# Per-head bias and decay rows spread over the partitions by TensorE products instead of broadcast transfers through DRAM

**Trace summary.** The page is one execution under the profiler, slowest core; times in us unless marked ns, Lnnn a source line. Parts: engine busy times, 40 slices in busy tenths (PEclk is TensorE's granted clock), DMA queues, the critical chain, the costliest instruction groups (busy, mean ns, idle before and its releaser), DMA issues.

```text
span 3412.5 us, 68322 instructions
## 1 busy us (share of the span) xinstructions
PE 3305.5 (97%) x24762; PEld 2944.2 (86%) x24762; DVE 2563.3 (75%) x4467; ACT 1605.2 (47%) x2548; POOL 130.2 (4%) x148
## 2 busy tenths in 40 slices
PE   9999999999999999988888999999999999999998
PEld 7888788888888777767777899899999999999998
DVE  8766686777768777766665688877777787777776
ACT  5445644444444655433334423454554545454543
POOL 1000000000000000000000001100001010101000
PEclk9999999999999999999999999999999999999999
DMA  7545455555555544420003545788878887878764
GB/s 252 172 157 169 149 185 174 193 177 194 178 193 179 167 157 144 140 81 13 6 28 106 176 152 185 246 284 269 286 265 296 276 322 265 306 252 320 244 222 160
DMA packets 176879, 660.45 MB, mean 194 GB/s; under 512 B 20185, under 2 KB 28521, under 8 KB 168049
## 3 DMA queue, kind: packets, MB, share of 16 engines
q1 hardware_dynamic: 159744, 559.15, 49.1%
q0 software_dynamic: 16944, 99.15, 8.1%
q10 hardware_dynamic: 32, 0.02, 0.0%
HBM read 642.18 MB, written 17.07 MB: 193 GB/s over the span
## 4 chain that ended last, share of the span: by engine, by line
PE 86%; DVE 8%; ACT 2%; issue 1%; DMA 1%; ACTq 0%; DVEq 0%; SPq 0%
PE bank L614 50%; PE bank L616 25%; PE bank L986 5%; PE bank L1289 2%; DVE hot_row L3088 2%; DVE w_lo L2106 1%; DMA raw<-in_v_tab 1%; DVE hot_col L3083 1%; ACT w_hi L1374 1%; DVE proj L2730 1%; PE bank L957 0%; PE bank L931 0%; PE bank L788 0%; PE bank L997 0%; PE bank L944 0%
## 5 line engine op out<-in xcount | busy, mean ns | idle before, releaser
L614 PE MATMUL bank<-h_two,w_hi 128*128 128x512 f32 (+1 forms) x5360 | 1818.6, 390 | 12.2 <-DVE h_two L2188 7.6
L616 PE MATMUL bank<-h_two,w_lo 128*128 128x256 f32 (+1 forms) x5360 | 1465.6, 273 | 0.0
L2106 DVE TENSOR_TENSOR w_lo<-raw,w_hi 128x1024 fp32r<-128x1024 f32 (+1 forms) x1054 | 1226.5, 1182 | 220.3 <-ACT w_hi L1374 218.4
L1374 ACT ACTIVATE w_hi<-raw 128x1024 fp32r<-128x1024 f32 (+1 forms) x1054 | 1043.3, 1022 | 451.3 <-PE bank L616 247.1
L614 PEld LDWEIGHTS bank<-h_two,w_hi 128*128 128x128 f32 x5360 | 1006.0, 188 | 200.3 <-issue 16.1
L616 PEld LDWEIGHTS bank<-h_two,w_lo 128*128 128x128 f32 x5360 | 1015.7, 190 | 1.1 <-issue 1.0
L614 PE MATMUL bank<-p_two,w_hi 128*128 128x448 f32 x1792 | 568.3, 376 | 1.4 <-DVE acc L2147 1.3
L616 PE MATMUL bank<-p_two,w_lo 128*128 128x224 f32 x1792 | 475.9, 266 | 0.0
L614 PEld LDWEIGHTS bank<-p_two,w_hi 128*128 128x128 f32 x1792 | 336.2, 188 | 33.3 <-DVE w_lo L2106 2.2
L616 PEld LDWEIGHTS bank<-p_two,w_lo 128*128 128x128 f32 x1792 | 342.3, 191 | 0.0
L1383 ACT ACTIVATE stage<-bank 128x256 f32<-128x256 f32 (+1 forms) x242 | 89.4, 369 | 399.3 <-PE bank L616 397.3
(11 more groups left out here) (422 smaller groups left out, 3222.8 us busy)
## 6 DMA issues: line engine op xcount, KB each, us to landing
raw<-in_u_tab SPq DMA_DIRECT2D x256, 512.0 KB, 5.1
raw<-in_v_tab SPq DMA_DIRECT2D x256, 512.0 KB, 5.3
raw<-in_w_up SPq DMA_DIRECT2D x176, 512.0 KB, 4.3
raw<-in_w_in SPq DMA_DIRECT2D x174, 512.0 KB, 3.8
raw<-in_w_out SPq DMA_DIRECT2D x64, 512.0 KB, 4.3
raw<-in_w_down SPq DMA_DIRECT2D x64, 512.0 KB, 3.5
raw<-in_w_pq SPq DMA_DIRECT2D x32, 512.0 KB, 4.8
gates<-g_stage POOLq DMA_DIRECT2D x14, 896.0 KB, 6.4
```

Of the source, the lines that this page charges most:

```text
L614: first = nc.tensor.matmul(o[:, 0:2 * width].rearrange("p (a t) -> p a t", a=2), wh, pair[:, :, 0:width], start=(k == 0), stop=False)
L616: last = nc.tensor.matmul(o[:, width:2 * width], wl, pair[:, 0, 0:width], start=False, stop=(k == nk - 1))
L1374: nc.scalar.activation(w_hi[c % 2][:, at:end], raw[c % 2][:, at:end], ACT.Copy).then_inc(hi_done, 1)
L2106: nc.vector.tensor_tensor(w_lo[c % 2][:, at:end], raw[c % 2][:, at:end], w_hi[c % 2][:, at:end].bitcast(F32), ALU.subtract).then_inc(lo_do ...
```

**Starting point.**

| what | value |
|---|---|
| median of 3 runs | 3414.51 us (3414.28 to 3415.36) |
| the profiled execution: its own time, span | 3414.28 us, 3412.5 us |
| granted TensorE clock, mean | 0.995 |
| busy: PE, PEld | 3305.5 us (97%), 2944.2 us (86%) |
| busy: DVE, ACT, POOL | 2563.3 us (75%), 1605.2 us (47%), 130.2 us (4%) |
| chain that ended last, by engine | PE 86%, DVE 8%, ACT 2%, issue 1%, DMA 1% |

**Reference program.**

```
proj = rms_norm(x) @ w_in                       # q, k, v, z, xbc, dt_raw
# attention, 8 heads of 128, all 256 tokens in one block
lg = q_h @ k_h.T * scale + rel_bias[t5_bucket(i - j), h];  lg = where(i >= j, lg, NEG)
attn_h = softmax(lg) @ v_h
# state-space part, 16 heads of 64, 2 groups; the kernel takes all 256 tokens as one segment
dt   = softplus(dt_raw + dt_bias)
acs  = cumsum(dt * -exp(a_log))                 # one row of 256 sums a head
decay[l, s] = exp(acs[l] - acs[s]) for l >= s
y_h  = (C @ B.T * decay_h) @ (x_h * dt_h) + d_skip * x_h
x    = x + rms_norm(concat(attn, ssm) @ w_out)  # then a gated FFN, then the second block
```

**Modification.** TensorE now makes each head's bias row and each head's running sums in all 128 partitions at once, with one column of the small operand repeated 128 times as the stationary matrix. For the bias that is one 128x512 product a head, after chunks 2 to 9; ScalarE copies each to `toep`, and GpSimd's queue stores it to DRAM, from which it is read back skewed as before. For the running sums it is a pair of products of 256 and 128 columns a head, after chunks 16 to 31, into one half of PSUM bank 5, where `segments` reads them. The product of 8x512, the rows' product of 16x256, their copies, the stores of both, and the broadcast transfers are gone.

```diff
-        bias_row = sb("bias_row", [P, 512], at=part)
-        acs_row = sb("acs_row", [P, 512], at=part)
+        toep = [sb(f"toep{j}", [P, 512], at=part) for j in range(2)]
...
-            def bias_rows():
-                pe.wait_ge(relb_loaded, 16)
-                pe.wait_ge(pool_set, 2)
-                nc.tensor.matmul(bank[3][0:HEADS1, :], relb[0:33, :], cst[0:33, C_BUCKET:C_BUCKET + 512],
-                                 start=True, stop=True).then_inc(toep_done, 1)
+            def toeplitz(h):
+                if h == 0:
+                    pe.wait_ge(relb_loaded, 16)
+                    pe.wait_ge(pool_set, 2)
+                if h >= 2:
+                    pe.wait_ge(toep_copied, h - 1)
+                nc.tensor.matmul(bank[3 + h % 2][:], relb[0:33, h:h + 1].to_broadcast([33, P]),
+                                 cst[0:33, C_BUCKET:C_BUCKET + 512], start=True, stop=True).then_inc(toep_done, 1)
...
                 if h == 0:
-                    pe.wait_ge(toep_copied, 1)
+                    pe.wait_ge(toep_copied, HEADS1)
...
-                nc.tensor.matmul(bank[5][:, 48:64], causal[:, 0:P], dta[:, 16:32], start=False, stop=True)
-                rows = bank[5][0:SSM_H, T:2 * T]
-                nc.tensor.matmul(rows, dta[:, 0:16], causal, start=True, stop=False)
-                nc.tensor.matmul(rows[:, P:T], dta[:, 16:32], causal[:, 0:P], start=False, stop=True
-                                 ).then_inc(acs_done, 1)
+                nc.tensor.matmul(bank[5][:, 48:64], causal[:, 0:P], dta[:, 16:32], start=False,
+                                 stop=True).then_inc(acs_done, 1)
...
+            def acs_rows(h):
+
+                if h == 0:
+                    pe.wait_ge(dt_step, 13)
+                else:
+                    pe.wait_ge(seg_done, h)
+                at = T * (h % 2)
+                nc.tensor.matmul(bank[5][:, at:at + T], dta[:, h:h + 1].to_broadcast([P, P]), causal,
+                                 start=True, stop=False)
+                nc.tensor.matmul(bank[5][:, at + P:at + T], dta[:, 16 + h:17 + h].to_broadcast([P, P]),
+                                 causal[:, 0:P], start=False, stop=True).then_inc(acsb_done, 1)
...
-                if n == 2:
-                    bias_rows()
+                if 2 <= n < 2 + HEADS1:
+                    toeplitz(n - 2)
...
+                if 0 <= n - SSM_AT < SSM_H:
+                    acs_rows(n - SSM_AT)
...
-            def bias_rows_copy():
-                act.wait_ge(toep_done, 1)
-                nc.scalar.activation(bias_row[0:HEADS1, :], bank[3][0:HEADS1, :], ACT.Copy).then_inc(toep_copied, 1)
+            def toep_copy(h):
+                act.wait_ge(toep_done, h + 1)
+                if h >= 2:
+                    act.wait_ge(toep_out[h % 2], 16 * (h // 2))
+                nc.scalar.activation(toep[h % 2][:], bank[3 + h % 2][:], ACT.Copy).then_inc(toep_copied, 1)
...
-                if n == 2:
-                    bias_rows_copy()
+                if 2 <= n < 2 + HEADS1:
+                    toep_copy(n - 2)
...
-                if n == 6:
-                    act.wait_ge(acs_rows, 1)
-                    act.dma_start(acs_d.rearrange("a (h t) -> (a h) t", t=T), acs_row[0:SSM_H, 0:T]
-                                  ).then_inc(acs_stored, 16)
...
-            pool.wait_ge(toep_copied, 1)
-            pool.dma_start(bias_d, bias_row[0:HEADS1, :]).then_inc(toep_out[0], 16)
-            pool.wait_ge(toep_out[0], 16)
             for h in range(HEADS1):
 
-                pool.dma_start(toep_d[h:h + 1, 0:P * 512].rearrange("a (p n) -> a p n", n=512),
-                               bias_d[h:h + 1, :].unsqueeze(1).to_broadcast([1, P, 512])
+                pool.wait_ge(toep_copied, h + 1)
+                pool.dma_start(toep_d[h:h + 1, 0:P * 512].rearrange("a (p n) -> (a p) n", n=512), toep[h % 2][:]
                                ).then_inc(toep_out[h % 2], 16)
...
-            pool.wait_ge(acs_stored, 32)
-            for q in range(4):
-                if q >= 2:
-                    pool.wait_ge(seg_done, 4 * q - 4)
-                pool.dma_start(quad[q % 2][:].rearrange("p h t -> p (h t)"),
-                               acs_d[0:1, 4 * T * q:4 * T * (q + 1)].to_broadcast([P, 4 * T])
-                               ).then_inc(acs_loaded[q % 2], 16)
...
             def segments(h):
-                if h % 4 == 0:
-                    dve.wait_ge(acs_loaded[h // 4 % 2], 16 * (HEADS1 // 2 + 2 - h // 4 % 2 + h // 8))
+                dve.wait_ge(acsb_done, h + 1)
                 if h >= 2:
                     dve.wait_ge(mt_done, h - 1)
-                b = quad[h // 4 % 2][:, h % 4, :]
+                b = bank[5][:, T * (h % 2):T * (h % 2) + T]
...
-                    nc.vector.tensor_copy(acs_row[0:SSM_H, 0:T], bank[5][0:SSM_H, T:2 * T]).then_inc(acs_rows, 1)
```

More of the change, by code:

```diff
@@ L400, in build @@
         bank = [ctx.enter_context(nc.psum_tensor(f"bank{j}", [P, 512], F32)) for j in range(8)]
-        bias_d = nc.dram_tensor("bias_rows", (HEADS1, 512), F32, kind="Internal").ap()
-        acs_d = nc.dram_tensor("acs", (1, SSM_H * T), F32, kind="Internal").ap()
         toep_d = nc.dram_tensor("toeplitz", (HEADS1, P * 512 + 512), F32, kind="Internal").ap()
@@ L430, in build @@
         cb_done, cb_masked = sem("cb_done"), sem("cb_masked")
-        acs_rows, seg_done, decay_done, mt_done, y_done, y_read, y_gated = (
-            sem("acs_rows"), sem("seg_done"), sem("decay_done"), sem("mt_done"), sem("y_done"),
+        acsb_done, seg_done, decay_done, mt_done, y_done, y_read, y_gated = (
+            sem("acsb_done"), sem("seg_done"), sem("decay_done"), sem("mt_done"), sem("y_done"),
             sem("y_read"), sem("y_gated"))
@@ L474, in build @@
         HEAD_KK, GN_SQ, GN_SUM = 5, 14, 6
-        acs_stored, acs_loaded = s_x[0], toep_out
         weighed, h_raw_done = mix_hi, dt_act
@@ L2020, in _ @@
             nc.gpsimd.memset(relb[32:33, :], NEG).then_inc(pool_set, 1)
-            pool.wait_ge(toep_copied, 1)
-            pool.dma_start(bias_d, bias_row[0:HEADS1, :]).then_inc(toep_out[0], 16)
-            pool.wait_ge(toep_out[0], 16)
             for h in range(HEADS1):
-                pool.dma_start(toep_d[h:h + 1, 0:P * 512].rearrange("a (p n) -> a p n", n=512),
-                               bias_d[h:h + 1, :].unsqueeze(1).to_broadcast([1, P, 512])
+                pool.wait_ge(toep_copied, h + 1)
+                pool.dma_start(toep_d[h:h + 1, 0:P * 512].rearrange("a (p n) -> (a p) n", n=512), toep[h % 2][:]
                                ).then_inc(toep_out[h % 2], 16)
             for j in range(2):
-                pool.wait_ge(toep_out[j], 16 * (HEADS1 // 2 + 1 - j))
+                pool.wait_ge(toep_out[j], 16 * (HEADS1 // 2))
             for h in range(HEADS1):
```

**Forecast.** TensorE was taken to bound the stage, so its added products less those removed, 11.7 + 7.2 - 0.9 - 0.7 = 17.3 us, lengthen the whole time to a forecast 3431.8 us, range 3427 to 3437.

**Effect.** New time over old: 1.0057, so slower.

The changed kernel takes 3434.85 us, the median of 4 runs (3428.19 to 3437.03), against 3414.94 us for the kernel before in 4 runs beside it (3414.28 to 3416.93): a ratio of 1.0057, 95% interval 1.0043 to 1.0070, so it is slower, by about half a per cent. Over 39 runs of the changed kernel the median is 3434.73 us (3426.42 to 3443.79). The profiled execution took 3434.73 us, with a span of 3432.9 us, 20.4 us more than before.

The account below looks back on a forecast made before the run.

Parts of the forecast that it names:

- TensorE bounds the stage: Up to 330 us TensorE waits once on another engine after the input landed, 1.7 us; work between chunks moves the end fully.
- The bias products at 0.9 us each: Between chunks on TensorE: eight products of 512 columns add 7.2 us; the one taken away returns 0.9 us.
- The decay pairs at 0.73 us each: Between chunks on TensorE: sixteen fp32 pairs of 256 and 128 columns add 11.7 us; the old pair returns about 0.7.
- The net of 17.3 us: TensorE's added time in the stage: 11.7 + 7.2 - 0.9 - 0.7 = 17.3 us.
- the removed transfers bring nothing back: Stores and broadcast loads through DRAM end no wait of TensorE, so nothing was counted for their removal.
- ScalarE's copies and VectorE's reads from PSUM cost nothing: Eight copies instead of one, and segments from PSUM: after the needed split or with a chunk's slack, nothing counted.
- The bias loads: Begin some seven chunks later, still ahead of the first logits; a late one would only lengthen the time.

**Why the prediction was right in the time, and where two of its terms missed.**

The main cause of the added time is TensorE's own time for the added products. The stretch of the first projection that holds them grew by 18.1 us (244.2 to 262.3), and the kernel before, with the same net products added and read by nobody, has the same 262.3 us and took 3432.31 us.

- That TensorE bounds the stage, so that work between its chunks moves the end by its whole length: right. Its waits up to 330 us stayed at two, the input and one of 1.5 us for a weight half. With the products cut to 16 columns for all but two heads, and all else of the change kept, the stretch fell from 262.3 to 250.7 us.
- The bias products at 0.9 us each, 7.2 us less the 0.9 of the old one, net 6.3 us: too small. The change of the bias alone lengthened the stretch by 8.5 us. The duration was taken from the busy time of the old product less a guess at its pipeline's tail; in its place a product of 512 columns takes 1.06 us, and where it stands alone between two chunks the steps into and out of it make 1.26 us of that. The seven added places cost 1.20 to 1.26 us each, and the first product, which stands where the old one stood, 1.06 instead of 0.95: 8.7 us in all, near the 8.5 measured.
- The decay pairs at 0.73 us each, 11.7 us less the 0.7 of the old pair, net 11.0 us: too large. The change of the decay alone lengthened the stretch by 9.1 us. A pair added ahead of a group of products that is there already costs 0.66 us, since its start-to-start time of 0.75 us counts the longer step into the next product, which that product had before as well, right behind the chunk. The sixteen groups grew by 10.4 us in all, and the old pair, counted at 0.7, gave back 0.86 us where it stood: 9.6 us. The half microsecond over lies in the chunks between, which took about 0.5 us less; why is not shown.
- The net of 17.3 us against 18.1 came out close by luck, since the two misses have opposite signs: the bias cost 2.2 us more than counted, the decay 1.9 us less. The forecast of 3431.8 us lies 3 us below the median of 3434.85; 0.8 of that is the stretch, and the rest is within the scatter, as 30 runs of the kernel before have a median of 3416.93 us where the forecast started from 3414.51.
- That the removed transfers bring nothing back: right as far as the runs tell. With all of them kept and the products added, but none of the new copies and PSUM reads, the stretch was as long as with the whole change, so the two together make no difference; each by itself was not tried, but neither ends a wait of TensorE.
- That ScalarE's copies and VectorE's reads from PSUM cost nothing: right for the end, as just said, though the reads are slower. The bias loads were issued from 93.0 us on instead of 55.8 and landed in at most 4.9 us, and VectorE first read the bias at 123.7 us, so they came in time. Groups by line of VectorE, mean ns, before:

```profile
L2336 DVE TENSOR_SCALAR seg<-quad,dts 128x256 f32<-128x256 f32 x16 | 5.5, 347 | 0.0
...
L2337 DVE TENSOR_SCALAR seg<-quad,dts 128x128 f32<-128x128 f32 x16 | 4.5, 280 | 0.0
```

and after:

```profile
L2332 DVE TENSOR_SCALAR seg<-bank,dts 128x256 f32<-128x256 f32 x16 | 7.6, 477 | 0.0
L2333 DVE TENSOR_SCALAR seg<-bank,dts 128x128 f32<-128x128 f32 x16 | 5.5, 341 | 0.0
```

They went from 347 to 477 ns and from 280 to 341 ns, 3.1 us in all, on an engine that waits for TensorE's chunks here by way of ScalarE's copies of them (49.0 us in 25 waits from 33 to 290 us). The Trainium skill (VectorE: DVE Perf Modes, section "Why PSUM operands drop a tier") says that PSUM has one read port for VectorE and that fp32 from there runs at the plain rate; the rise in these rows agrees: 128 more columns take 67 ns from SBUF (280 to 347) and 136 ns from PSUM (341 to 477).

The Trainium skill (FP8 and Floating Point Precision, section "TensorE Precision Notes") counts four passes for a product in full fp32. In the chunks, at a granted clock of 1.00 (2.4 GHz), a product of 256 columns takes 0.11 us to the next start (48.59 to 48.70 us in the changed kernel), about one column a cycle. An estimate from both is 4 x 384 / 2.4 = 640 ns for a decay pair, and the group's growth of 0.66 us agrees; for the 512 columns it is 853 ns, and the 1.06 us of the trace is more.

**What to carry to other kernels.**

Where the profile shows an engine at work without a wait, moving data movement onto it costs its full price, and the transfers that it replaces give back nothing if none of them ended a wait: here 18.1 us for nothing. Price an inserted product by the period of the neighbours with and without it, not by its busy time or by the start of the next: a product alone between two others cost 1.26 us where its own interval was 1.06, and a pair ahead of a like group 0.66 where its interval was 0.75. For a change of half a per cent, compare a stretch framed by the same two instructions in both traces, since whole times scattered by 19 us over 30 runs of one kernel.

**What the runs showed of the hardware that was not expected.**

Whole times of one kernel scattered by 19 us here (30 runs of the kernel before, 3407.42 to 3426.66 us), and the profiles show part of that in stages that the change does not touch. In the second block's stage of small dependent products TensorE was busy 219.5 of 255.9 us before, and the mean granted clock was 0.97, between its two levels of 1.2 and 2.4 GHz; with the change 0.96 and 259.4 us, with the cut products 0.99 and 253.2 us. Up to 1475 us, with TensorE busy almost throughout (1449 of the 1475 us before), the mean is 1.00 in these profiles. Over whole runs the clock goes with the time: of the 30, the 12 with a mean granted clock of 0.995 have a median of 3412.8 us, the 18 with 0.993 or 0.994 one of 3419.8. The profile with the decay half alone is of a run of 3433.11 us, against a median of 3425.54, and its excess lies behind that stage: 1674.3 us from there to the end, where the kernel before has 1664.3. What makes the scatter was not tried.
